# First loads in smaller pieces, two zero matmuls ahead, and the stick-breaking values of two heads together, in a two-layer block kernel

## What was changed

- The first loads: x comes as chunks 0 and 1 alone and then in pairs as before; slot 0 in three parts (columns 0:256 on ScalarE's queue, 256:1024 and 1024:2048 on SyncE's), slot 1 in two halves. Of the scale columns the first 8 (the gains of the first norm) are loaded ahead of everything on ScalarE's queue; the other 381 and the constants follow after the last chunk of x is rounded. Rounding and subtraction (`part_high`, `part_low`) follow in the same pieces.
- VectorE sets one tile of `z1` to zero (`idle`), and TensorE multiplies it by itself twice into bank 5, ahead of the first product.
- The stick-breaking values of heads 0 and 1 are done in one call after head 1, and those of 2 and 3 after head 3; within a call the two heads alternate block by block. For this, odd heads keep their weights in the last four tiles of `z1` (`sbw`), and `sb_pv` counts pairs.

```diff
+        idle = z1[:, ORDER1[-1], :]
+        sbw = (ab, z1[:, Z1_TILES - NT:Z1_TILES, :])
...
-            x_pair(0)
-            sp.dma_start(raw[:, 0, 0:512], ins["w_slots"][0, :, 0:512]).then_inc(sem("w0_raw"), 16)
+            sp.dma_start(xT[:, 0, :], ins["x"][:, 0, :]).then_inc(sem("first_in"), 16)
+            sp.dma_start(xT[:, 1, :], ins["x"][:, 1, :]).then_inc(sem("next_in"), 16)
+            sp.dma_start(raw[:, 0, 256:1024], ins["w_slots"][0, :, 256:1024]).then_inc(sem("next_in"), 16)
             x_pair(1)
-            sp.dma_start(raw[:, 0, 512:2048], ins["w_slots"][0, :, 512:2048]).then_inc(sem("w_raw0"), 16)
+            sp.dma_start(raw[:, 0, 1024:2048], ins["w_slots"][0, :, 1024:2048]).then_inc(sem("w_raw0"), 16)
             x_pair(2)
             x_pair(3)
-            load(1, 1)
+            sp.dma_start(raw[:, 1, 0:1024], ins["w_slots"][1, :, 0:1024]).then_inc(sem("w1_raw"), 16)
+            sp.dma_start(raw[:, 1, 1024:2048], ins["w_slots"][1, :, 1024:2048]).then_inc(sem("w_raw1"), 16)
...
-            act.dma_start(vec[:, :], ins["vec"]).then_inc(sem("vec_in"), 16)
+            act.dma_start(vec[:, 0:KD], ins["vec"][:, 0:KD]).then_inc(sem("first_in"), 16)
+            act.dma_start(raw[:, 0, 0:256], ins["w_slots"][0, :, 0:256]).then_inc(sem("w0a_in"), 16)
...
-            act.wait_ge(sem("vec_in"), 16)
+            act.wait_ge(sem("first_in"), 2 * 16)
...
+            def part_high(b, c0, c1, loaded, count, done):
+
+                act.wait_ge(sem(loaded), count)
+                act.activation(wh[:, b, c0:c1], raw[:, b, c0:c1], ACT.Copy).then_inc(sem(done), 1)
 
             for k in range(KD):
-                if k % 2 == 0:
+                if k == 1:
+                    act.wait_ge(sem("next_in"), 2 * 16)
+                elif k and k % 2 == 0:
                     act.wait_ge(sem(f"x_in{k // 2}"), 16)
                 x_high(0, k)
                 if k == 0:
-                    first_high("w0_raw", 0)
-                if k == 2:
-                    first_high("w_raw0", 1)
-                    act.dma_start(cst[:, :, :], ins["cst"]).then_inc(sem("cst_in"), 16)
-            high(1, 1)
+                    part_high(0, 0, 256, "w0a_in", 16, "part_hi")
+                if k == 1:
+                    part_high(0, 256, 1024, "next_in", 2 * 16, "part_hi")
+                if k == 3:
+                    part_high(0, 1024, 2048, "w_raw0", 16, "w_hi")
+            act.dma_start(vec[:, KD:], ins["vec"][:, KD:]).then_inc(sem("vec_in"), 16)
+            act.dma_start(cst[:, :, :], ins["cst"]).then_inc(sem("cst_in"), 16)
+            part_high(1, 0, 1024, "w1_raw", 16, "part_hi")
+            part_high(1, 1024, 2048, "w_raw1", 16, "w_hi")
             for k in range(KD):
                 x_square(0, k)
             high(2, 0)
+            act.wait_ge(sem("vec_in"), 16)
...
-                        if n:
-                            act.wait_ge(sem("sb_pv"), n)
-                        act.activation(ab[:, b, 0:w], ps[:, b, 0:w], ACT.Abs).then_inc(sem("sb_abs"), 1)
+                        if n >= 2:
+                            act.wait_ge(sem("sb_pv"), n // 2)
+                        act.activation(sbw[n % 2][:, b, 0:w], ps[:, b, 0:w], ACT.Abs).then_inc(sem("sb_abs"), 1)
...
-            pe.wait_ge(sem("w0_lo"), 1)
+            pe.wait_ge(sem("idle_in"), 1)
+            for _ in range(2):
+                nc.tensor.matmul(ps[:, 5, :], idle[:, 0:P], idle, start=True, stop=True)
             for k in range(KD):
-                if k == 2:
+                if k < 2:
+                    pe.wait_ge(sem("part_lo"), k + 1)
+                if k == 4:
                     pe.wait_ge(sem("w_lo"), 3)
                 pe.wait_ge(sem("x_l"), k + 1)
                 for t in range(2):
                     in1_piece(t, k)
-            pe.wait_ge(sem("w_lo"), 1 + 3)
+            pe.wait_ge(sem("part_lo"), 3)
             for t in (2, 3):
                 for k in range(KD):
+                    if t == 2 and k == 4:
+                        pe.wait_ge(sem("w_lo"), 1 + 3)
                     in1_piece(t, k)
...
-                if n == 0:
+                if p == 0:
                     pe.wait_ge(sem("ev_in1"), OPEN_TILES)
-                if n == 2:
-                    pe.wait_ge(sem("sb_y"), 1)
-                pe.wait_ge(sem("sb_w"), NT * n + NT)
+                else:
+                    pe.wait_ge(sem("sb_y"), p)
+                pe.wait_ge(sem("sb_w"), NT * 2 * (p + 1))
                 for b in range(NT):
-                    last = nc.tensor.matmul(ps[h, 4, b * P:S], vst[:, p, b, h], ab[:, b, 0:S - b * P],
-                                            start=(b == 0), stop=(b == NT - 1))
+                    for e in range(2):
+                        h = slice(HD * e, HD * e + HD)
+                        last = nc.tensor.matmul(ps[h, 4, b * P:S], vst[:, p, b, h], sbw[e][:, b, 0:S - b * P],
+                                                start=(b == 0), stop=(b == NT - 1))
                 last.then_inc(sem("sb_pv"), 1)
...
-                sb_values(n)
+                if n % 2:
+                    sb_values(n // 2)
...
+            dve.memset(idle, 0.0).then_inc(sem("idle_in"), 1)
```

More of the change, by code:

```diff
@@ L693, in sb_logs @@
                         act.wait_ge(sem("sb_abs"), i)
-                        act.activation(ab[:, b, 0:w], ab[:, b, 0:w], ACT.Exp, scale=-1.0).then_inc(sem("sb_e"), 1)
+                        act.activation(sbw[n % 2][:, b, 0:w], sbw[n % 2][:, b, 0:w], ACT.Exp, scale=-1.0).then_inc(sem("sb_e"), 1)
                     if a >= 2:
@@ L697, in sb_logs @@
                         act.wait_ge(sem("sb_e"), i)
-                        act.activation(ab[:, b, 0:w], ab[:, b, 0:w], ACT.Ln, bias=v("one")).then_inc(sem("sb_l"), 1)
+                        act.activation(sbw[n % 2][:, b, 0:w], sbw[n % 2][:, b, 0:w], ACT.Ln, bias=v("one")
+                                       ).then_inc(sem("sb_l"), 1)
             def sb_weights(n):
@@ L704, in sb_weights @@
                     act.wait_ge(sem("sb_cum"), i)
-                    act.activation(ab[:, b, 0:w], ps[:, b, 0:w], ACT.Exp).then_inc(sem("sb_w0"), 1)
+                    act.activation(sbw[n % 2][:, b, 0:w], ps[:, b, 0:w], ACT.Exp).then_inc(sem("sb_w0"), 1)
             def sb_out(p):
-                act.wait_ge(sem("sb_pv"), 2 * p + 2)
+                act.wait_ge(sem("sb_pv"), p + 1)
                 act.activation(yT[:, p, :], ps[:, 4, :], ACT.Copy).then_inc(sem("sb_y"), 1)
@@ L1712, in weight_low, with part_low @@
                                   ).then_inc(sem("w_lo"), 1)
-            def first_low(half):
-                c = slice(512 * half, 512 if half == 0 else 2048)
-                dve.wait_ge(sem("w_hi" if half else "w0_hi"), 1)
-                dve.tensor_tensor(wl[:, 0, c], raw[:, 0, c], wh[:, 0, c].bitcast(F32), ALU.subtract
-                                  ).then_inc(sem("w_lo" if half else "w0_lo"), 1)
+            def part_low(b, c0, c1, high_done, count, done):
+                dve.wait_ge(sem(high_done), count)
+                dve.tensor_tensor(wl[:, b, c0:c1], raw[:, b, c0:c1], wh[:, b, c0:c1].bitcast(F32), ALU.subtract
+                                  ).then_inc(sem(done), 1)
             dve.sem_inc(sem("x_tile"), 8)
@@ L1723, in _ @@
                 if k == 0:
-                    first_low(0)
-                if k == 2:
-                    first_low(1)
-            weight_low(1)
+                    part_low(0, 0, 256, "part_hi", 1, "part_lo")
+                if k == 1:
+                    part_low(0, 256, 1024, "part_hi", 2, "part_lo")
+                if k == 3:
+                    part_low(0, 1024, 2048, "w_hi", 1, "w_lo")
+            part_low(1, 0, 1024, "part_hi", 3, "part_lo")
+            part_low(1, 1024, 2048, "w_hi", 2, "w_lo")
             for k in range(KD):
@@ L1775, in masked @@
                     dve.wait_ge(sem("sb_w0"), NT * n + a + 1)
-                    dve.scalar_tensor_tensor(ab[:, b, 0:P], ab[:, b, 0:P], 3.0e38, upper, ALU.min, ALU.mult
-                                             ).then_inc(sem("sb_w"), 1)
+                    own = sbw[n % 2][:, b, 0:P]
+                    dve.scalar_tensor_tensor(own, own, 3.0e38, upper, ALU.min, ALU.mult).then_inc(sem("sb_w"), 1)
             def head_normed(z):
```

5 lines of the change are left out of this document (2 added, 3 removed).

## The computation

```
h = rmsnorm(x, attn_norm_w)                    # 512 x 1024
proj = h @ w_in                                # 3072 columns: q, k, v of 4 stick-breaking heads,
                                               # q, k, v of 8 chunked heads, 3 x 256 conv channels
# stick-breaking attention, per head, 64 wide, z = q.k / 8:
#   A[t, s] = sigmoid(z[t, s]) * prod over s < j < t of (1 - sigmoid(z[t, j]))   for s < t
y_sb = A @ v
```

## Where the time went without the edit

| | |
|---|---|
| time, median of 3 runs | 2642.7 us (2642.53 to 2644.01) |
| profiled execution: time | 2642.51 us |
| profiled execution: span, first to last instruction | 2640.7 us |
| TensorE busy | 2609.4 us, 99% |
| VectorE busy | 1606.1 us, 61% |
| ScalarE busy | 1042.4 us, 39% |
| mean granted clock of TensorE | 0.998 |

### One profiled run, no edit

How to read it: one execution, slowest core, us unless ns; L and a number is a source line. 1 busy time by engine, 2 the same in 40 slices (tenths; PEclk the granted TensorE clock), 3 DMA queues, 4 the chain that set the end, 5 groups by cost and what they waited for, 6 DMA issues and landing times.

```text
span 2640.7 us, 33826 instructions
## 1 busy us (share of the span) xinstructions
PE 2609.4 (99%) x12608; PEld 2115.0 (80%) x12608; DVE 1606.1 (61%) x2402; ACT 1042.4 (39%) x1349; POOL 432.6 (16%) x179
## 2 busy tenths in 40 slices
PE   8999999999999999999999999999999999999998
PEld 6777888888776788888888888888888888888886
DVE  4577211203999976579998988888344444444444
ACT  4565322214347763232223555555322222222223
POOL 0001455542021104434444000000000000000000
PEclk9999999999999999999999999999999999999999
DMA  5112222222222222224333454464565555555552
GB/s 185 48 51 78 96 95 95 100 96 96 96 84 76 69 96 96 106 77 145 146 147 142 171 212 183 191 238 183 214 216 192 194 195 195 195 193 195 195 191 96
DMA packets 121736, 374.37 MB, mean 142 GB/s; under 512 B 7552, under 2 KB 73216, under 8 KB 92736
## 3 DMA queue, kind: packets, MB, share of 16 engines
q1 hardware_dynamic: 117968, 333.74, 35.8%
q10 hardware_dynamic: 2016, 35.26, 3.4%
q0 software_dynamic: 1680, 4.46, 0.6%
HBM read 301.86 MB, written 69.21 MB: 141 GB/s over the span
## 4 chain that ended last, share of the span: by engine, by line
PE 92%; DVE 6%; ACT 1%; issue 1%; DMA 0%; POOL 0%; POOLq 0%; SPq 0%; DVEq 0%; ACTq 0%
PE ps L1096 28%; PE ps L1098 28%; PE ps L1097 28%; DVE z L2004 3%; PE ps L1619 2%; DVE wl L1711 1%; PE ps L1577 0%; PE ps L1399 0%; PE ps L1283 0%; ACT wh L566 0%; PE ps L1294 0%; PE ps L1412 0%; PE ps L1388 0%; PE ps L1310 0%; PE ps L1219 0%
## 5 line engine op out<-in xcount | busy, mean ns | idle before, releaser
L1096 PE MATMUL ps<-hh,wh 128*128 128x512 f32 x1968 | 783.9, 398 | 10.8 <-DVE wl L1717 8.5
L1098 PE MATMUL ps<-hh,wl 128*128 128x512 f32 x1968 | 769.0, 391 | 0.0
L1097 PE MATMUL ps<-hl,wh 128*128 128x512 f32 x1968 | 768.1, 390 | 0.0
L566 ACT ACTIVATE wh<-raw 128x2048 fp32r<-128x2048 f32 x217 | 414.8, 1912 | 774.3 <-PE ps L1098 772.5
L2293 DVE TENSOR_TENSOR wl<-raw,wh 128x2048 fp32r<-128x2048 f32 x101 | 231.3, 2290 | 432.1 <-ACT wh L566 432.1
L1096 PEld LDWEIGHTS ps<-hh,wh 128*128 128x128 f32 x1968 | 370.4, 188 | 101.2 <-issue 15.3
L1098 PEld LDWEIGHTS ps<-hh,wl 128*128 128x128 f32 x1968 | 370.3, 188 | 79.1
L1097 PEld LDWEIGHTS ps<-hl,wh 128*128 128x128 f32 x1968 | 370.9, 188 | 74.1 <-issue 0.7
L1097 PE MATMUL ps<-gal,wh 128*128 128x512 f32 x1024 | 398.7, 389 | 0.0
L1096 PE MATMUL ps<-gah,wh 128*128 128x512 f32 x1024 | 398.7, 389 | 0.0
L1098 PE MATMUL ps<-gah,wl 128*128 128x512 f32 x1024 | 398.7, 389 | 0.0
(11 more groups left out here) (289 smaller groups left out, 3038.6 us busy)
## 6 DMA issues: line engine op xcount, KB each, us to landing
raw<-in_w_slots SPq DMA_DIRECT2D x217, 1024.0 KB, 4.8
a_spill<-ast SPq DMA_DIRECT2D x64, 512.0 KB, 2.6
gate_table<-stage ACTq DMA_DIRECT2D x8, 4096.0 KB, 13.0
at<-a_spill SPq DMA_DIRECT2D x64, 512.0 KB, 5.7
tt<-gate_table SPq DMA_DIRECT2D x64, 512.0 KB, 6.8
lnb<-z POOLq DMA_DIRECT2D x36, 64.0 KB, 2.0
xT<-in_x SPq DMA_DIRECT2D x4, 512.0 KB, 7.3
bt<-in_rel_tiles POOLq DMA_DIRECT2D x1, 2048.0 KB, 11.9
```

The costliest lines, as they stand in the source:

```text
L566: act.activation(wh[:, b, :], raw[:, b, :], ACT.Copy).then_inc(sem("w_hi"), 1)
L1096: nc.tensor.matmul(bank, whi, xhi, start=start, stop=False)
L1097: nc.tensor.matmul(bank, whi, xlo, start=False, stop=False)
L1098: return nc.tensor.matmul(bank, wlo, xhi, start=False, stop=stop)
```

## A guess before measuring

TensorE, 92% of the chain that ended last, was taken to bound the kernel. Savings of 4.60 + 2.35 = 6.95 us from 2642.5, with 0.2 put back to the median, gave 2635.8 us; range 2633.6 to 2638.8.

## Timing with the edit

The edit hardly moved the run time (-0.21%).

The changed kernel takes 2637.15 us in the median of 15 runs (2635.32 to 2640.15), the kernel before 2642.63 us (2642.22 to 2644.22): 5.5 us less, a ratio of 0.9979 (95% interval 0.9971 to 0.9986). Timed again on another occasion, beside three experiments, it took 2636.87 against 2643.07 us, 6.2 us less (0.9979, interval 0.9970 to 0.9988). The forecast was 2635.8 us with a range of 2633.6 to 2638.8. The range holds it, but the gain of 6.9 us that was forecast came out 1.4 us smaller, on the second occasion 0.7 us.

The account below looks back on a forecast made before the run.

Parts of the forecast that it names:

- The pairing, 4.60 us: Stick-breaking values: two heads side by side cost what one does, 2 x 2.30 instead of 4 x 2.30 us.
- rival 2: Stick-breaking values: the heads overlap only by half, 2.73 us a pair, 0.86 us less saved, 2636.6; chance 0.06.
- rival 5: Stick-breaking values: the pair runs one head after the other, only the start's gain remains, 2640.4; chance 0.03.
- rival 6: Stick-breaking values: each change of column half also empties the array, 2.4 us slower, 2645.1; chance 0.01.
- The rule of c = 1.67 ns a column and f = 0.17 us: Values on TensorE: time is columns x c + f, fitting 1280 columns in 2.30 us and 512 in 1.02 us.
- The rule on order: Stick-breaking values: strict matmul order makes a head's second pass wait and block the other head, 2.73 us a pair.
- No stall at head 3: Sums of head 3: TensorE arrives 2.30 us earlier, yet 0.4 us remain at the third block, so no wait.
- The start, 2.35 us: First loads: the stream behaves as if begun at 7.98 us at full speed instead of 10.35, saving 2.35 us.
- rival 3: The start gives less, 0.5 to 1.4 us, by cold clock or late "next_in": 2636.7 to 2637.7; chance 0.17.
- 'next_in' makes 1052 and lands at 6.8: First loads: the second pieces, 256 KB of x and 384 KB of weights, bring 1052 KB in total, landing at 6.8 us.
- weights low at 6.7: Chunk 0: the low part of its weights is ready at 6.7 us, so TensorE starts at about 6.75.
- I expect the lift to last: Zero matmuls: a raised clock survives 1.9 us of idling before the first real matmul; without the lift 1.0 us lost.

Follow-up runs that it names:

- the new order of pieces: Changed kernel with first loads reordered on SyncE's queue (x, columns 0:512, second x, columns 512:1024): 2636.53 us with three zero matmuls, 2637.23 without.

## Looking back

### Why the prediction was right, and where it was not

- **The pairing, 4.60 us.** Right in mechanism and size: 2.30 us for 16 records, 4.5 us between the marks and 4.5 us alone in the medians. Rivals 2, 5 and 6 fall. The rule of c = 1.67 ns a column and f = 0.17 us had no part in that: two forms always fix two constants, and the new calls have the same 1280 columns as the old. What carried the forecast, and what the trace bears out, is the reading of the earlier trace rows, that two heads side by side cost what one does.
- **The rule on order.** The Trainium skill, "TensorE: Matmul & The Clock Gate", section "The mechanism", says that matmuls start and end strictly in order and that a weight load overlaps running matmuls only when its row group differs. The prediction drew 2.73 us a pair from it; the measured 2.30 decides. The records do start in order, as the page has it; the step that did not happen is that the second head's first record waits behind the first head's second: the records of the two heads alternate, 0.01 us apart (76.62, 76.63, 77.10, 77.11). On the weight loads the trace differs from the page: those for the second records of both heads start at 76.67 and 76.68 us, while the first records run, and all use the same rows.
- **No stall at head 3.** Right to 0.02 us: 0.42 us to spare instead of 0.44.
- **The start, 2.35 us.** This is the term that was mis-sized. Alone it measured 1.65 us (with an interval from 3.7 us gained to 1.1 us lost); on top of the pairs 1.1 us (2638.28 to 2637.15, from two occasions; 1.0 when each is held against the kernel before beside it). The median of 2637.15 lies just above what the forecast itself allowed (2634.3 to 2637.0) and inside rival 3, which named both things that were seen: a late "next_in" and a cold clock. The range holds the result because it took rival 3 in. Two steps of the term did not hold in every execution.
- **"'next_in' makes 1052 and lands at 6.8."** It landed at 7.66 us in one trace and at 6.9 in the other. Over the six traces with these loads it is 6.8 to 6.9 in three, and 7.2 to 7.7 in the others. So the line through the old landings gives the early ones rightly, and what it lacked is a spread of 0.9 us, upwards only. From the landing on, its chain was right: 2.53 us to chunk 1 in the trace, 2.55 forecast.
- **"weights low at 6.7."** The first 128 KB of weights were taken to be there by 5.2 us at the latest. They landed at 6.3 and 5.7 us, so chunk 0 started at 7.22 and 6.65 us instead of 6.75. The sum does not hang on it, since chunk 1 starts later by its own data.
- **"I expect the lift to last."** The clock was at the lower level from the first real matmul to about 13.2 us in one trace and to about 9.5 in the other. The prediction gave the cost if the lift failed as 1.0 us; the first trace has (13.2 - 10.2) / 2 = 1.5 us, the second next to nothing, because the clock came up just as chunk 1 began. As far as the traces show, there was no lift that could last: all four records of zeros have the slow spacing (3.78 us in both traces, and 3.39 us where the clock rose under them), and no window before 13 us shows a fall. The evidence given for a lasting lift, a fall after 3.31 us of idling, said little either way: a fall came after 2.56 us in one trace, none after 2.08 us in another, and none after 3.31 us near 770 us in a third. That the second trace had the forecast gain was luck of the clock.
- **"All later work hangs on TensorE, so it is passed on."** Right: apart from the clock near 770 us and 0.6 to 0.8 us at the end of three traces, which nothing here explains, all the marks behind the start are the same to 0.1 us.
- **The chance of 0.02 for slower by over 5.3 us** has no rival behind it: rival 6, the only one that is slower, gives 2.4 us.

### What to carry to other kernels

Cost a pairing of half-array matmuls from a place where the kernel already alternates; here that reading held to the hundredth of a microsecond. At the start, work out each chunk's chain (landing, rounding, subtraction), give each landing a spread and not a moment, and split the work on the engine that ends the chain before raising the clock: a full-speed TensorE that waits for data gains nothing. Warm-up matmuls were worth 0.7 us with the new order of pieces (three against none) and 0.55 us in the changed kernel (four against none); on a start that still waits for its data they gained nothing. And time a change of a microsecond beside its rival, in many executions: single traces of one program differed by 2.1 us at the start mark and by 1.6 us in the second block.

### What was not expected of the hardware

- Two traces of one program had the clock rise at 13.2 and at 9.5 us, with the same activity until 5.25 us: 3.78 us of zero matmuls, then idle until the first real one.
- The clock fell from 2.4 to 1.2 GHz at about 11.2 us under running matmuls, after 2.56 us without any.
- In the fifth and sixth microsecond the same loads moved 202 and 259 GB/s in one trace of the changed kernel, 279 and 293 in the other, and 331 and 340 without the zero matmuls, at engines that are busy in all three. The new order has 270 and 217 GB/s with three zero matmuls, and 302 and 324 without. The kernel before has 354 and 378, and 311 and 399 with four zero matmuls ahead. So the zero matmuls are as much a suspect as the small pieces; no run separates the two, and this stays open.
